# Start of a decoder layer: mixer norm's vector loaded with the first weights, first two history tiles interleaved

### What does this kernel compute?

```python
hn = rmsnorm(x, g_mix)                      # x: 1024 tokens x 1024, g_mix: 1024
proj = jnp.einsum('btd,dc->btc', hn, w_in)  # q, k, v, o, gates, u side by side
...
k = proj[..., W:2 * W] * (dh ** -0.5)
v = proj[..., 2 * W:3 * W]
gates = proj[..., 4 * W:4 * W + 2 * H] + b_gate
...
C_new = g_end * C + jnp.einsum('bhs,bhsv,bhsk->bhvk', w_end, vc, kc)
```

### Which lines change?

`g_mix` (8 numbers in each partition) no longer has a transfer of its own. It lies in memory in front of the first half of weight chunk 0, and both come in one transfer into one tile `first`, of which the weight ring is the rest. History tiles 0 and 1 lie interleaved in memory (partition, channel block, tile, token); they come in three transfers (channel blocks 0-1, 2-3, 4-7, each for both tiles) in place of six, and each of the three pieces is rounded and split by one instruction for both tiles, in place of one for each tile. The order of transfers changes with it, and history tile 3 may now be loaded when the second piece has been split.

```diff
-FIRST_K = ((0, 2), (2, 4))
-REST_K = 4
+PAIR_K = ((0, 2), (2, 4), (4, 8))
...
-    g_mix_c = place("g_mix_c", [P, KT])
...
-    ring = place("ring", [P, NRING, KV])
+    first = place("first", [P, KT + NRING * KV])
+    g_mix_c = first[:, 0:KT]
+    ring = first[:, KT:].rearrange("p (i c) -> p i c", i=NRING)
...
-            load_first(0, 0)
-            sp.dma_start(g_mix_c[:], g_mix_d).then_inc(g_mix_in, 16)
-            load_first(1, 0)
+            load_pair(0)
             load_chunk(1)
-            load_first(0, 1)
-            load_first(1, 1)
+            load_pair(1)
             load_chunk(2)
             load_chunk(3)
-            load_hist(0)
-            load_hist(1)
+            load_pair(2)
...
+            for piece, (a, b) in enumerate(PAIR_K):
+                pool.wait_ge(*at("pair_hi", piece + 1))
+                pool.tensor_tensor(pair_mov[1][:, a:b], pair_raw[:, a:b], pair_mov[0][:, a:b].bitcast(F32), ALU.subtract)\
+                    .then_inc(ev["pair_lo"], 1)
...
+            def pair_hi(piece):
+                act.wait_ge(pair_in[piece], 16)
+                ks = slice(*PAIR_K[piece])
+                act.activation(pair_mov[0][:, ks], pair_raw[:, ks], ACT.Copy).then_inc(ev["pair_hi"], 1)
...
-            act.dma_start(raw_chunk(0)[:, 0:W], w_kv_d[0, :, 0:W]).then_inc(half_in, 16)
+            act.dma_start(first[:, 0:KT + W], w_first_d).then_inc(half_in, 16)
             act.dma_start(raw_chunk(0)[:, W:KV], w_kv_d[0, :, W:KV]).then_inc(ring_in[0], 16)
...
-            first_hi(0, 0)
-            act.wait_ge(g_mix_in, 16)
+            pair_hi(0)
             act.wait_ge(half_in, 16)
             hi(0)
-            first_hi(1, 0)
             hi(1)
-            first_hi(0, 1)
-            first_hi(1, 1)
+            pair_hi(1)
             hi(2)
             hi(3)
-            hist_hi(0)
-            hist_hi(1)
+            pair_hi(2)
```

More of the change, by code:

```diff
@@ L86 @@
 STEPS = {
-    "pool_set": "ones_set*2 half_set rows_zeroed first_lo*4 ubuf_first own_xn_lo",
+    "pool_set": "ones_set*2 half_set rows_zeroed pair_lo*3 ubuf_first own_xn_lo",
     "pool_second": "v_tok_one s_decayed win1 win2 win3 win4 h_rstd s_rstd",
-    "act_norm": "tables first_hi*4 own_sq wg_hi*2 own_std own_xn_hi hist_std",
+    "act_norm": "tables pair_hi*3 own_sq wg_hi*2 own_std own_xn_hi hist_std",
     "act_gates": "gates_rows row_abs row_exp row_ln f_abs f_exp f_ln hist_w g_row em_row s_exp",
@@ L119, in trunk_program @@
     x_own_d = inp("x_own", [P, KT, E])
-    x_hist_d = inp("x_hist", [HT, P, KT, P])
+    x_pair_d = inp("x_pair", [P, KT, 2, P])
+    x_hist_d = inp("x_hist", [HT - 2, P, KT, P])
     x_rows_d = inp("x_rows", [HT, P, D])
@@ L123, in trunk_program @@
     consts_d = inp("consts", [P, NCONST])
-    g_mix_d = inp("g_mix_cols", [P, KT])
+    w_first_d = inp("w_first", [P, KT + W])
     w_kv_d = inp("w_kv", [KT, P, KV])
@@ L216, in trunk_program @@
     xh_raw = place("xh_raw", [P, 3, KT, P])
-    xh_mov = [place(f"xh_mov{i}", [P, 2, KT, P], F32R) for i in range(3)]
+    xh_mov = place("xh_mov", [P, 3, 2, KT, P], F32R)
+    pair_raw = xh_raw[:, 0:2].rearrange("p j k t -> p (j k t)").rearrange("p (k j t) -> p k j t", k=KT, j=2)
+    pair_mov = [xh_mov[:, 0:2, x].rearrange("p j k t -> p k j t") for x in range(2)]
     hist_end = at[0]
@@ L305, in at @@
             return ev[name], step_value[name][nth - 1]
-        g_mix_in, vecs_in, consts_in, x_own_in, wg_in, C_in = (sem(n) for n in ("g_mix_in", "vecs_in", "consts_in", "x_own_in", "wg_in", "C_in"))
+        vecs_in, consts_in, x_own_in, wg_in, C_in = (sem(n) for n in ("vecs_in", "consts_in", "x_own_in", "wg_in", "C_in"))
         xh_in = [sem(f"xh_in{i}") for i in range(3)]
-        first_in = [[sem(f"first_in{j}_{i}") for i in range(len(FIRST_K))] for j in range(2)]
+        pair_in = [sem(f"pair_in{i}") for i in range(len(PAIR_K))]
         ring_in = [sem(f"ring_in{i}") for i in range(NSLOT)]
@@ L401, in trunk_program @@
         OUT_BANK = (7, 2, 3, 4) * 2
-        FIRST_MORE = {J_MORE: ((kv_done, HT + 1), (xh_lo, HT)), J_MORE + NMORE[0] + NMORE[1]: (at("outer_done"), (row_ssq, HT))}
+        FIRST_MORE = {J_MORE: ((kv_done, HT + 1), (xh_lo, HT - 2)), J_MORE + NMORE[0] + NMORE[1]: (at("outer_done"), (row_ssq, HT))}
         WARM_UP = 14
@@ L422, in load_hist, with load_pair @@
             def load_hist(j):
[L423 to L431, removed]
+                if j == 3:
+                    sp.wait_ge(*at("pair_lo", 2))
+                elif j == 4:
+                    sp.wait_ge(*at("pair_lo", 3))
+                elif j > 4:
+                    sp.wait_ge(xh_lo, j - 4)
+                sp.dma_start(xh_raw[:, j % 3], x_hist_d[j - 2]).then_inc(xh_in[j % 3], 16)
+            def load_pair(piece):
+                ks = slice(*PAIR_K[piece])
+                sp.dma_start(pair_raw[:, ks], x_pair_d[:, ks]).then_inc(pair_in[piece], 16)
             def load_rows(j):
@@ L535, in hist_lo @@
             def hist_lo(j):
-                pool.wait_ge(xh_hi, j + 1)
-                ks = slice(REST_K if j < 2 else 0, KT)
-                pool.tensor_tensor(xh_mov[j % 3][:, 1, ks], xh_raw[:, j % 3, ks], xh_mov[j % 3][:, 0, ks].bitcast(F32),
+                pool.wait_ge(xh_hi, j - 1)
+                pool.tensor_tensor(xh_mov[:, j % 3, 1], xh_raw[:, j % 3], xh_mov[:, j % 3, 0].bitcast(F32),
                                    ALU.subtract).then_inc(xh_lo, 1)
[L542 to L547, removed]
+            for piece, (a, b) in enumerate(PAIR_K):
+                pool.wait_ge(*at("pair_hi", piece + 1))
+                pool.tensor_tensor(pair_mov[1][:, a:b], pair_raw[:, a:b], pair_mov[0][:, a:b].bitcast(F32), ALU.subtract)\
+                    .then_inc(ev["pair_lo"], 1)
+            for j in range(2, 4):
                 hist_lo(j)
@@ L615, in hist_hi @@
             def hist_hi(j):
-                act.wait_ge(xh_in[j % 3], 16 * (j // 3 + 1))
+                act.wait_ge(xh_in[j % 3], 16 * ((j - 2) // 3 + 1))
                 if j >= 3:
                     act.wait_ge(kv_done, j - 2)
[L619 to L625, removed]
+                act.activation(xh_mov[:, j % 3, 0], xh_raw[:, j % 3], ACT.Copy).then_inc(xh_hi, 1)
+            def pair_hi(piece):
+                act.wait_ge(pair_in[piece], 16)
+                ks = slice(*PAIR_K[piece])
+                act.activation(pair_mov[0][:, ks], pair_raw[:, ks], ACT.Copy).then_inc(ev["pair_hi"], 1)
             def row_squares(j):
@@ L841, in sample_product @@
                 ins.then_inc(s_added, 1)
-            dve.wait_ge(g_mix_in, 16)
+            dve.wait_ge(half_in, 16)
             lo(0)
@@ L849, in _ @@
             dve.wait_ge(wg_in, 16)
-            dve.tensor_tensor(wg_f[:], wg_raw[:], along(g_mix_c[:], 2 * H), ALU.mult).then_inc(ev["wg_scaled"], 1)
+            dve.tensor_tensor(wg_f[:], wg_raw[:], along(g_mix_c, 2 * H), ALU.mult).then_inc(ev["wg_scaled"], 1)
             dve.wait_ge(*at("own_sq"))
@@ L866, in _ @@
             dve.wait_ge(*at("own_xn"))
-            dve.tensor_tensor(hn[:], own_f[:], along(g_mix_c[:], E), ALU.mult).then_inc(ev["own_hn"], 1)
+            dve.tensor_tensor(hn[:], own_f[:], along(g_mix_c, E), ALU.mult).then_inc(ev["own_hn"], 1)
             hist_gates(2)
@@ L1223, in tokens @@
             def tokens(j, x, k):
-                return xn_mov[:, k, x, CHUNK] if j == HT else xh_mov[j % 3][:, x, k, :]
+                return xn_mov[:, k, x, CHUNK] if j == HT else xh_mov[:, j % 3, x, k, :]
             def kv_parts(j):
@@ L1248, in kv_tokens @@
                         if head:
-                            if j < 2 and k == 0:
-                                pe.wait_ge(*at("first_hi", j + 1))
+                            if j == 0 and k == 0:
+                                pe.wait_ge(*at("pair_hi", 1))
                             elif j == HT:
                                 pe.wait_ge(*at("own_xn_lo"))
[L1253 to L1256, removed]
+                            elif j == 0 and k == PAIR_K[1][0]:
+                                pe.wait_ge(*at("pair_lo", 2))
+                            elif j == 0 and k == PAIR_K[2][0]:
+                                pe.wait_ge(*at("pair_lo", 3))
+                            elif j >= 2 and first:
+                                pe.wait_ge(xh_lo, j - 1)
                             if j == 0 and k:
@@ L1261, in kv_tokens @@
                                 pe.wait_ge(v_evac, min(j, HT) - 1)
-                        if j < 2 and k == 0 and x:
-                            pe.wait_ge(*at("first_lo", j + 1))
+                        if j == 0 and k == 0 and x:
+                            pe.wait_ge(*at("pair_lo", 1))
                         if j == 0 and k and w is kv_lo:
@@ L1529 @@
                                 w[:, 4 * W + H:u_at]], axis=1).reshape(KT, P, KV),
-        "g_mix_cols": np.ascontiguousarray(by_channel(g_mix[0])),
+        "w_first": np.concatenate([by_channel(g_mix[0]), w[0:P, W:2 * W]], axis=1),
```

(3 more changed lines are left out.)

### What does the profiler show before the change?

How to read it: one execution, slowest core, us unless ns; L and a number is a source line. 1 busy time by engine, 2 the same in 40 slices (tenths; PEclk the granted TensorE clock), 3 DMA queues, 4 the chain that set the end, 5 groups by cost and what they waited for, 6 DMA issues and landing times.

```text
span 274.2 us, 5463 instructions; the slowest of 8 cores (272.2 to 274.2 us)
## 1 busy us (share of the span) xinstructions
PE 266.4 (97%) x1925; PEld 249.2 (91%) x1925; DVE 144.0 (53%) x263; ACT 89.2 (33%) x174; POOL 37.2 (14%) x38
## 2 busy tenths in 40 slices
PE   7799999999999999999999999999999999999993
PEld 7599999999999879999999999999999999999992
DVE  0258717840421439142861166666775767667552
ACT  3467357030423210000323473423224233332433
POOL 2181235531000006101411100000000000000000
PEclk9799999999999999999999999999999999999998
DMA  6999277200099104999999999999999999994002
GB/s 135 285 334 322 104 293 239 78 2 0 16 304 330 41 2 118 231 352 286 311 351 312 40 109 351 344 338 347 344 292 327 339 348 338 338 339 161 1 2 77
DMA packets 19539, 60.89 MB, mean 222 GB/s; under 512 B 3764, under 2 KB 4280, under 8 KB 19512
## 3 DMA queue, kind: packets, MB, share of 16 engines
q1 hardware_dynamic: 18928, 59.48, 71.5%
q10 hardware_dynamic: 584, 1.06, 1.7%
HBM read 59.41 MB, written 1.12 MB: 221 GB/s over the span
## 4 chain that ended last, share of the span: by engine, by line
PE 94%; DMA 3%; ACT 1%; DVE 0%; issue 0%; SPq 0%; DVEq 0%; ACTq 0%
PE ps L1188 37%; PE ps L1269 34%; PE ps L1446 11%; PE ps L1408 5%; DMA xh_raw<-x_hist 3%; PE ps L1339 2%; PE ps L1455 1%; ACT xn2n L775 0%; PE ps L1197 0%; PE ps L1397 0%; PE ps L1366 0%; PE ps L1358 0%; PE ps L1346 0%; PE ps L1357 0%; PE ps L1370 0%
## 5 line engine op out<-in xcount | busy, mean ns | idle before, releaser
L1269 PE MATMUL ps<-kv_hi,xh_mov 128*128 128x512 f32 x336 | 63.8, 326 | 1.9 <-ACT kv_hi L613 1.5
L1269 PEld LDWEIGHTS ps<-kv_hi,xh_mov 128*128 128x128 f32 x336 | 52.9, 192 | 7.5 <-issue 2.6
L1188 PEld LDWEIGHTS ps<-xn2n,more 128*128 128x128 f32 x368 | 43.0, 191 | 1.0
L1188 PE MATMUL ps<-xn2n,more 128*128 128x129 f32 x368 | 43.1, 274 | 0.0
L1269 PE MATMUL ps<-kv_lo,xh_mov 128*128 128x512 f32 x168 | 35.6, 321 | 0.0
L1269 PEld LDWEIGHTS ps<-kv_lo,xh_mov 128*128 128x128 f32 x168 | 28.0, 190 | 2.5
L1188 PEld LDWEIGHTS ps<-xn2n,ring 128*128 128x128 f32 x240 | 28.0, 191 | 0.6
L1188 PE MATMUL ps<-xn2n,ring 128*128 128x129 f32 x240 | 28.1, 274 | 0.0
L768 ACT ACTIVATE hid_hi<-hid 128x128 fp32r<-128x128 f32 x22 | 6.8, 310 | 56.3 <-DVE hid L1151 48.9
L1113 DVE TENSOR_TENSOR wd_lo<-more,wd_hi 128x1024 fp32r<-128x1024 f32 x12 | 14.7, 1226 | 8.9 <-ACT wd_hi L747 8.9
L539 POOL TENSOR_TENSOR xh_mov<-xh_raw,xh_mov 128x1024 fp32r<-128x1024 f32 (+1 forms) x7 | 16.3, 2346 | 21.9 <-ACT xh_mov L620 21.9
(11 more groups left out here) (259 smaller groups left out, 371.7 us busy)
## 6 DMA issues: line engine op xcount, KB each, us to landing
more<-w_gu SPq DMA_DIRECT2D x24, 512.0 KB, 14.7
ring<-w_gu SPq DMA_DIRECT2D x20, 512.0 KB, 14.8
more<-w_down SPq DMA_DIRECT2D x12, 512.0 KB, 15.6
ring<-w_down SPq DMA_DIRECT2D x10, 512.0 KB, 15.8
ring<-w_quo SPq DMA_DIRECT2D x8, 512.0 KB, 10.8
ring<-w_kv SPq DMA_DIRECT2D x7, 516.0 KB, 10.9
more<-w_out SPq DMA_DIRECT2D x7, 512.0 KB, 8.3
xh_raw<-x_hist SPq DMA_DIRECT2D x5, 512.0 KB, 5.4
```

The source lines that it names most:

```text
L1188: ins = pe.matmul(out, w[:, i, :], mov(k), start=begin and i == 0, stop=end and i == len(ks) - 1)
L1269: ins = pe.matmul(out, tokens(j, x, k), c(w[:, k]), start=first and head, stop=last and w is kv_lo)
```

### What were the times without the change?

| what | value |
|---|---|
| device time, 3 executions | 294.21 us median (293.81 to 295.04) |
| span of the profiled execution, slowest core (core 3) | 274.2 us; all cores 272.2 to 274.2 us |
| TensorE matmuls busy | 266.4 us, 97% of the span |
| VectorE, ScalarE, GpSimd busy | 144.0, 89.2, 37.2 us |
| share of the last chain that is TensorE / transfers / ScalarE | 94% / 3% / 1% |
| moved by the transfers | 60.89 MB, 222 GB/s on average |
| TensorE's wait for the end of the scaled weights (line 613) | 1.5 us in 2 waits, in the first 26 us |
| TensorE's wait for a rounded history tile (line 625) | 0.4 us in 1 wait |

### What was predicted before the run?

TensorE hardly waits from about 10 us to the end, so only its start counts. An earlier start (0.4 us) plus the clock (0.35 us), some 0.7 us of 294.2, gave 293.5 us, within 292.4 to 294.7.

### What happened to the run time?

The kernel now needs 0.97% more time.

The changed kernel took 296.92 us in the median of 6 executions (295.87 to 298.18), the kernel before, timed beside it, 293.74 us (292.49 to 295.04, 6 executions). The ratio is 1.0097 with a 95% interval of [1.0067, 1.0128]: slower by about 1%, some 3 us.

The account below looks back on a forecast made before the run.

Parts of the forecast that it names:

- the second half of chunk 0 stays where it is: Kernel start: this half of weight chunk 0, landing at 8.15 us, was to land unchanged or 0 to 0.3 us earlier.
- the wider first rounding: Kernel start: first rounding twice as wide, 0.3 us more before the first scaling, hidden by a landing that comes later anyway.
- the sum: Predicted gain: 0.4 us from the earlier start plus 0.35 us from the clock, some 0.7 us of 294.2.
- the wait for tile 1's rounded piece: Kernel start, slowest core: TensorE's 0.40 us wait for this piece was to be removed by the change.
- the wait for the vector: Kernel start, slowest core: the first scaled weights' 1.09 us wait for the norm's vector; its transfer was to be removed.
- chunk 1 keeps its place in the queue: Block 1's weights: bytes in the queue unchanged, scaling ends at 13.16 us, so of 0.4 to 0.7 us 0.4 is left.
- Even odds that no core dips to 1.2 GHz: Clock after the idle stretch: less idling gives even odds of no dip, worth up to 0.7 us, 0.35 on average.
- The way to the other side: Kernel start: wide first piece lands late, scaling slips, TensorE idles, more cores dip: 295.0 us; slower by over 0.5% got 0.04.

### Why was the prediction wrong?

It forecast 293.5 us within 292.4 to 294.7, a little faster than the 294.21 us known then; measured were 296.92 us, with the kernel before at 293.74 us beside it. At nearly full clock, on other chips or under another condition, the loss came again: 278.88 us against 276.52 us. The main cause of the outcome: by taking the small rows away from the head of SyncE's queue the change let chunk 1, in rows of 4128 bytes, share the DMA engines with chunk 0's second half, which is needed first. The numbers are from these later runs. The data of other transfers moved ahead of chunk 0's last row rose from 374 to 1113 KB in nearly the same number of rows (396 and 388); the second half's scaling began at 9.9 us instead of 7.2 us in the median of the cores; tile 0 was done at 33.7 us instead of 31.5; on the slowest cores the rest of the kernel was the same to within 0.2 us. A ratio of 1.0076 at 276.5 us is 2.1 us, which is what tile 0 came later. With that half moved from ScalarE's queue to SyncE's, ahead of chunk 1, and all else as changed, the ratio was 1.0014.

- That the second half of chunk 0 stays where it is or comes 0 to 0.3 us earlier, since fewer small packets are ahead of it: this is the step that failed, in size and in sign. It counted the small packets as a burden on the engines. They were also turns in which chunk 1 did not move. With only the vector loaded together with the first weights this half was scaled 1.5 us later, and with both parts of the change 2.7 us later. A useless transfer of 128 rows of 32 bytes put ahead of chunk 1 brought the ratio down to 1.0023.
- That the wider first rounding lies in front of a landing that comes later anyway: right. In all eight cores the second half was the last to come. Its width cost 0.2 us (0.63 instead of 0.42 us), where 0.3 was allowed. But it also started 1.4 us later (6.5 instead of 5.1 us), because the interleaved piece landed later, and for that the sum had no term.
- That the wait for tile 1's rounded piece goes: right, and no such wait is in the trace after. That the wait for the vector goes: right, and worth nothing, since the second half came later in any case; with only the vector loaded together with the first weights the first scaling started at 4.53 us on the slowest core, and the time did not change (ratio 1.0007).
- That chunk 1 keeps its place in the queue and its scaling, which ended at 13.16 us, stops a part of the gain: wrong the other way round. Chunk 1 had landed by the time chunk 0 was complete; on all eight cores its scaling ran directly behind. It had come early at chunk 0's cost.
- Even odds that no core dips to 1.2 GHz, worth 0.35 us on average: this went the other way too. Since the wait grew, a mean clock under 0.993 went from 16% to 86% of the core executions, and the mean clock of a core from 0.995 to 0.989. With 22 warm-up matmuls in place of 14, which shorten the idle stretch, it was back at 0.994, and the ratio at 1.0056; what this is worth on the device time is not settled. On one core a stretch at that level costs 1.5 us: 23.5 to 23.8 us from the second half's scaling to tile 0's copy with it, 22.1 to 22.2 us without it, in one execution. By that, my estimate is that the changed kernel's median core would have been at 9.9 + 22.2 = 32.1 us without it, 0.6 us behind the kernel before and not 2.1 us: at that core the larger part of the loss is the low clock that the longer wait brings. The start of this chain is the same late landing.
- The way to the other side that the prediction named (a late wide piece, a late scaling, more idle time, more dips, 295.0 us) had the signs right, but put the lateness in the wrong transfer. It got 4% for a move over 0.5%, far too little for a kernel whose first matmuls depend on the order of landings.
- The profile of before and the times of before were taken as one condition. A span of 274.2 us beside 294.21 us was the hint that they were not: device time was the slowest span plus 1.5 to 1.6 us in all later runs.

Of the chain, it is shown that chunk 1's place beside chunk 0's second half makes most of the loss: a run that changed only the order took it away, and one that added small rows took most of it away. That the two queues share by rows is argued from the counts; no run changed only the length of chunk 1's rows. Nor was chunk 1 only issued later: the change also brought its issue forward, from 2.44 to 1.50 us. With the spare transfer it was issued at 1.97 us and its first row still moved later (5.6 us) than in the kernel before (5.2 us), so the issue time can be only a part.

### What carries over to other kernels?

Before merging or removing small transfers at the start, write down which bytes the first matmul needs, and what stands on the other queue beside them. Here the two queues shared the DMA engines as if by rows, and rows of 4128 bytes that were needed later took the bytes from rows of 2080 bytes that were needed first. Put what is needed first ahead of the rest on the same queue. Look at the clock as well: in the changed kernel waits of up to 1.6 to 3.4 us for the second half, depending on the core, were followed by a stretch at half clock on all eight cores; in the kernel before, where the longest waits for the scaled weights were 0.2 to 2.4 us, on three. And compare the span in a profile with the device time before using its clock.

### What did the runs show of the hardware that was not expected?

- One kernel in two conditions: the kernel before took 293.7 us in the first measurement and 276.5 us on two chips later, and the changed kernel's mean granted clock was 0.91 in the first case and 0.99 in the second, with stretches at 0.81 while TensorE was busy all the time, and not on all cores of a die at once (from 20 to 32 us 0.81 on cores 2 and 3, 1.00 on cores 0 and 1). The ratio of the two kernels was 1.0097 and 1.0076, with overlapping intervals.
- A useless transfer of 4 KB took a kernel from a ratio of 1.0076 to one of 1.0023.
- Landings differ much among the cores of one execution: in the changed kernel at full clock the second half's scaling began between 9.15 us (core 6) and 12.25 us (core 4), and the latest core sets the time.
